# An encoder layer on eight cores: at two seams, the sum of the attention output's squares is taken two units later

## The chip, the cores and the metric

The kernel runs on all 8 cores of one Trainium2 chip. Each core computes 2048 of the 4 x 4096 tokens, half a sequence, and no core waits for another. The metric is the device time of the slowest core in microseconds. The median before is 1438.89 us.

The engines are named as in the profile: PE is TensorE (PEld its weight loads), ACT is ScalarE, DVE is VectorE, POOL is GpSimd, SP is SyncE. Each runs its own instruction list in order and waits on semaphores for the others.

## The reference

One encoder layer. The attention group and a recurrent group are normalised apart, concatenated and projected; then an MLP, a gated embedding and a last norm follow.

```python
h = x
hn = rms_norm(h, mix_norm[l])
z = hn @ w_in[l]
...
y_attn = block_attention(q, k, v)              # 8 query heads, 2 key/value heads, 4096 keys
...
y_lru = hr * jax.nn.gelu(xg)
y = jnp.concatenate([rms_norm(y_attn, attn_out_norm[l]), rms_norm(y_lru, lru_out_norm[l])], axis=-1)
h = h + y @ w_out[l]
m = rms_norm(h, mlp_norm[l]) @ w_up[l]
h = h + jnp.square(jax.nn.relu(m)) @ w_down[l]
gate = jax.nn.sigmoid((rms_norm(h, ple_norm[l]) @ w_ple_gate[l]).astype(jnp.float32)).astype(h.dtype)
h = h + gate * (p[l] @ w_ple_proj[l])
return rms_norm(h, final_norm)
```

The change touches `rms_norm(y_attn, ...)`: its sum of squares, when TensorE takes it.

## The kernel before

After input projections and the recurrent group comes the attention sweep: 256 slots (`PAIRS`), counted by `m`. In slot `m` PE issues the scores of the next slot (`qk(2m+2)` and `qk(2m+3)`, rows `ps<-QT,KT`), then multiplies this slot's exponentials by the values (`pv`, rows `ps<-PT,VX`), while ACT takes the exponentials (`exp`, rows `PT<-ps`). Sixteen slots make one head group of one block of 512 tokens, and four groups a block. After a group, DVE moves its sums out at the start of slot `m` = 16u+16 (`sums_out`, rows `dn<-ps`), takes four reciprocals in that slot and the next (`recip`), and at the end of the second one multiplies the output by them (rows `y<-y,dn`, 4 instructions). POOL then squares the result (`y_sq`, rows `ysq<-y`).

The rest of the layer, the tail, is cut into units for a block `tb` that are dealt into the same slots, so that they run beside the attention of later blocks. A unit has a part on PE, on DVE, and often on ACT or POOL. The unit kinds that matter here:

- `assq` (attention sum of squares): PE adds the four `ysq` tiles over the partitions (16 matmuls, rows `ps<-ysq,ones`); ACT takes logarithm and exponential (two rows `rra`, in `root`, behind a table load); DVE scales `y` by the result (4 rows `yan<-y,prm,rra`). The next block's first `out` unit waits for all four.
- `out`: the output projection of one column block (rows `ps<-GX,ring` and `ps<-yan,ring`).
- `pgate`: the gate's matmuls (32, rows `ps<-hb,ring`), DVE's move out of PSUM (`gz<-ps,rr`, L1278), ACT's tanh (`gz<-gz`). `proj`: 8 matmuls (rows `ps<-pb,WP`) and two DVE instructions (`gz<-gz,ps`, `H<-gz,H`, L1284).

`tail_units` (line 99) writes the order of a block's units, `late_units` (line 94) those of the previous block that come behind the next block's `assq`. `WINDOWS` (line 143) gives the first and the last slot for each block, and the loop under it deals the units over them in proportion to `COST`. The engines go through `SLOTS` and `todo` in this order: PE issues a slot's units behind `pv`, or ahead of it where `m % 16 == 0`; DVE does a slot's units ahead of `recip`; ACT does the units of slot `m - 1` behind slot `m`'s two exponentials, and a `pgate`'s tanh when it comes to the unit behind it.

Each unit's result lies in PSUM bank 6 or 7 in turn, in the order of the units. `bank_free` makes PE wait until the result two units earlier has been read: by DVE for `pgate`, `proj` and `out`, by ACT for `assq` (`EMPTIES`).

```python
if USE_BEFORE[k] >= 0:
    by, n = EMPTIED[USE_BEFORE[k]]
    e.wait_ge(s_fa if by == "a" else s_fd, n)
```

The seams are where block 0's tail meets block 1's (slots 125 to 134) and block 1's meets block 2's (slots 189 to 198). Block 3 and the end of block 2 run behind the sweep, from a list `LAST`.

Of the kernel before, what the change touches and what calls it, by code (L numbers as in the profile page):

```python
# [92 lines left out]

def late_units(tb):

    return [("pgate", tb, 6), ("proj", tb, 5), ("pgate", tb, 7), ("proj", tb, 6), ("proj", tb, 7)]


def tail_units(tb):

    us = [("assq", tb)]
    if 1 <= tb < 3:

        us += late_units(tb - 1)
        us += [("out", tb, d) for d in range(4)] + [("hssq", tb - 1, 2)] + [("out", tb, d) for d in range(4, 8)]
    else:
        us += [("gap", 4.3)] + [("out", tb, d) for d in range(8)]
    us += [("gap", 1.5)]
    for j in range(32):
        us += [("up", tb, j)]  # L110
        if 1 <= tb < 3 and j < 8:
            us += [("fin", tb - 1, j)]
        if j == (11 if 1 <= tb < 3 else 3):
            us += [("hssq", tb, 0)]
    us += [("down", tb, d, part) for d in range(8) for part in range(4)]
    us += [("gap", 3.0), ("hssq", tb, 1), ("pgate", tb, 0)]
    for d in range(1, 6):
        us += [("pgate", tb, d), ("proj", tb, d - 1)]
    if tb >= 2:
        us += late_units(tb) + [("gap", 2.5), ("hssq", tb, 2)]  # L120
    return us
# [5 lines left out]
def added(tb, k):  # L127

    return tb < 2 or (tb == 2 and k == 0)
# [9 lines left out]

PAIRS = NIT // 2  # L140
THIRD = tail_units(2)
CUT = THIRD.index(("down", 2, 5, 0))
WINDOWS = [([("lssq", tb_) for tb_ in range(4)], 20, 52), (tail_units(0), 67, 131), (tail_units(1), 131, 195), (THIRD[:CUT], 195, 256)]

SLOTS = [[] for _ in range(PAIRS)]
for us_, lo_, hi_ in WINDOWS:
    costs_ = [u_[1] if u_[0] == "gap" else 0.22 if u_[0] == "hssq" and added(*u_[1:]) else COST[u_[0]] for u_ in us_]
# [5 lines left out]

REST = [u_ for u_ in THIRD[CUT:] if u_[0] != "gap"]
FOURTH = [u_ for u_ in tail_units(3) if u_[0] != "gap"]
N_DOWN = sum(1 for u_ in REST if u_[0] == "down")
LAST = (REST[:8] + FOURTH[:1] + REST[8:N_DOWN] + FOURTH[1:5] + REST[N_DOWN:-1] + FOURTH[5:9] + REST[-1:] + FOURTH[9:])
# [1604 lines left out]
```

## Time and profile before

| | |
|---|---|
| median of 3 runs | 1438.89 us (1436.92 to 1589.04) |
| the profiled execution's own time | 1440.15 us |
| its span, slowest core (core 4) | 1438.6 us |
| spans of the eight cores | 1431.0 to 1438.6 us |
| mean granted TensorE clock, by core | 0.949 to 0.957 |
| PE busy | 86% of the span |
| ACT, DVE, POOL busy | 63%, 47%, 32% |

A timeline row gives start, length, engine, line, operation and count, and in brackets how long the engine sat idle before it and what ended that. Idle time of an engine that nothing waits for costs nothing. Matmul ends are modelled, so start-to-start distances are used for PE.

### The profile page before, as it was taken

Reading aid. Unit: us, or ns where it says so; the run is one execution under the profiler, and the core shown is the slowest. Engines: PE = TensorE matmul, PEld = TensorE weight load, DVE = VectorE, ACT = ScalarE, POOL = GpSimd, SP = SyncE. Lnnn points to the kernel's source line nnn. Section 1 sums busy time; section 2 is a strip of 40 time slices with the busy share of each in tenths; the row PEclk is TensorE's granted clock in tenths of the full one; section 3 lists DMA queues with packets and bytes.
Section 4 is the critical chain, followed back from the end, with each engine's and each line's share of the span. In section 5 each row is a group of like instructions: output and inputs, shape, how many; then the busy total and the mean of one; then the engine's idle time right before and its main releaser. Section 6 shows DMA issues by size and latency. Waiting matters only on the chain.

```text
span 1438.6 us, 35726 instructions; the slowest of 8 cores (1431.0 to 1438.6 us)
## 1 busy us (share of the span) xinstructions
PE 1234.6 (86%) x13643; PEld 520.0 (36%) x13688; DVE 681.6 (47%) x930; ACT 907.7 (63%) x1122; POOL 465.9 (32%) x461
## 2 busy tenths in 40 slices
PE   2899998747176778999998899999889999999995
PEld 1355553212022222444443343443334434444442
DVE  1578773798863323334125352331635422464226
ACT  4444566887999898756667765666787667330014
POOL 1456441111002202543123653222364321246314
PEclk9899999878689899999999999999999999999998
DMA  8523459999900060322221143423124242345431
GB/s 230 97 38 62 79 75 117 103 116 103 103 1 1 1 205 5 107 106 90 101 108 60 63 152 112 156 90 105 44 90 133 94 159 78 137 137 193 147 146 59
DMA packets 45235, 144.03 MB, mean 100 GB/s; under 512 B 13456, under 2 KB 22800, under 8 KB 34192
## 3 DMA queue, kind: packets, MB, share of 16 engines
q1 hardware_dynamic: 32480, 110.29, 22.6%
q0 software_dynamic: 12592, 31.46, 18.2%
q8 instruction: 115, 1.88, 0.5%
q14 instruction: 48, 0.39, 0.1%
HBM read 164.81 MB, written 29.36 MB: 135 GB/s over the span
## 4 chain that ended last, share of the span: by engine, by line
PE 67%; ACT 14%; issue 8%; DVE 8%; DMA 1%; POOL 1%; DVEq 0%; ACTq 0%; POOLq 0%
PE ps L665 66%; ACT PT L988 7%; ACT L995 2%; ACT lr L988 2%; DMA xT<-xT 1%; ACT la L988 1%; DVE y L1278 1%; DVE dn L1511 1%; DVE gz L1278 1%; DVE HF L1463 1%; DVE gz L1284 1%; POOL ylq L472 1%; DVE H L1284 1%; ACT winq L988 0%; ACT GX L988 0%
## 5 line engine op out<-in xcount | busy, mean ns | idle before, releaser
L988 ACT ACTIVATE PT<-ps,misc 128x1024 bf16<-128x1024 f32 x512 | 537.2, 1122 | 193.4 <-PE ps L665 193.4
L665 PE MATMUL ps<-hb,ring 128*32 128x512 bf16 (+1 forms) x3646 | 229.8, 384 | 7.6 <-DVE gz L1278 4.3
L665 PE MATMUL ps<-AT,ring 128*32 128x512 bf16 (+1 forms) x3033 | 232.6, 379 | 0.5 <-issue 0.2
L665 PE MATMUL ps<-QT,KT 64*128 64x512 bf16 x1024 | 173.1, 392 | 65.1 <-ACT PT L988 59.5
L665 PE MATMUL ps<-PT,VX 128*32 128x512 bf16 x3072 | 218.7, 391 | 0.9 <-DVE dn L1278 0.9
L472 POOL TENSOR_TENSOR AT<-rl 128x512 bf16<-128x512 f32 x128 | 137.5, 1077 | 166.0 <-DVE rl L1281 165.5
L1281 DVE TENSOR_SCALAR rl<-ps 128x512 f32<-128x512 f32 x128 | 88.2, 691 | 184.3 <-PE ps L665 179.4
L1278 DVE TENSOR_TENSOR gz<-ps,rr 128x512 f32<-128x512 f32 x64 | 44.2, 690 | 257.8 <-PE ps L665 255.2
L665 PEld LDWEIGHTS ps<-AT,ring 128*32 128x32 bf16 (+1 forms) x3040 | 106.3, 97 | 114.6 <-issue 1.1
L665 PEld LDWEIGHTS ps<-hb,ring 128*32 128x32 bf16 (+1 forms) x3648 | 103.9, 98 | 116.8 <-issue 18.6
L665 PEld LDWEIGHTS ps<-QT,KT 64*128 64x128 bf16 x1024 | 38.8, 94 | 200.1 <-issue 199.5
L665 PEld LDWEIGHTS ps<-PT,VX 128*32 128x32 bf16 x3072 | 60.4, 96 | 125.9 <-issue 96.7
L665 PE MATMUL ps<-xT,winf 128*128 128x512 bf16 x371 | 92.7, 393 | 11.0 <-DVE winf L1281 5.3
L472 POOL TENSOR_TENSOR sqn<-H 128x512 f32<-128x512 f32 x49 | 51.0, 1041 | 142.9 <-DVE H L1278 116.4
L665 PE MATMUL ps<-XR,dg 128*128 128x512 bf16 x317 | 82.2, 419 | 9.4 <-ACT la L988 8.4
L472 POOL TENSOR_TENSOR ysq<-y 128x512 bf16<-128x512 f32 x16 | 17.6, 1103 | 221.9 <-DVE y L1278 221.9
L988 ACT ACTIVATE hbl<-H,prm 128x512 bf16<-128x512 f32 x16 | 11.4, 721 | 105.9 <-DVE H L1278 105.9
L665 PE MATMUL ps<-xcb,wbd 128*128 128x512 bf16 x91 | 28.7, 421 | 49.7 <-ACT la L988 35.3
L665 PE MATMUL ps<-hbl,ring 128*128 128x512 bf16 x313 | 70.0, 379 | 0.4
L567 POOL CAST xcb<-xc 128x1024 bf16<-128x1024 f32 x16 | 27.2, 1697 | 126.2 <-DVE xc L1281 126.2
L665 PE MATMUL ps<-winq,xT 128*128 128x256 bf16 (+1 forms) x380 | 61.8, 311 | 0.7 <-ACT winq L988 0.3
L605 POOL TENSOR_TENSOR sumh<-sumh,sqn 128x512 f32<-128x512 f32 x42 | 54.1, 1289 | 6.0
(135 smaller groups left out, 1500.8 us busy)
## 6 DMA issues: line engine op xcount, KB each, us to landing
ring<-wbf SPq DMA_DIRECT2D x80, 1024.0 KB, 5.3
wbf<-wst POOLq DMA_DIRECT2D x20, 1024.0 KB, 99.0
H<-xT SPq DMA_DIRECT2D x4, 2048.0 KB, 12.2
xT<-xT POOLq DMA_DIRECT2D x7, 1024.0 KB, 8.7
out<-H SPq DMA_DIRECT2D x24, 256.0 KB, 7.7
wsq<-w_in SPq DMA_DIRECT2D x8, 384.0 KB, 6.0
wsf<-w_in SPq DMA_DIRECT2D x8, 256.0 KB, 8.8
wsg<-w_in SPq DMA_DIRECT2D x8, 256.0 KB, 10.3
```

The costliest lines, as they stand in the source:

```text
L472: return e.tensor_tensor(out=out, in0=in_, in1=in_, op=ALU.mult)
L567: e.tensor_copy(out=xcb[n % 4].full(), in_=xc[n % 4].full()).then_inc(s_xcb, 1)
L605: q.on(e.tensor_tensor(out=sum_h.full(), in0=sum_h.full(), in1=sq_n[d % 2].full(), op=ALU.add))
L665: return e.matmul(out, lhsT=lhsT, rhs=rhs, start=start, stop=stop)
L988: return e.activation(out=out, in_=in_, func=func, **kw)
L995: e.preload_act_table_set(TABLES[names[0]])
L1278: return e.tensor_tensor(out=out, in0=in0, in1=in1, op=op)
L1281: return e.tensor_scalar(out=out, in0=in0, scalar1=s1, scalar2=None, op0=op0)
L1284: return e.scalar_tensor_tensor(out=out, in0=in0, scalar=scalar, in1=in1, op0=op0, op1=op1)
L1463: e.tensor_tensor_scan(out=o_, data0=a_, data1=u_, initial=init, op0=ALU.mult, op1=ALU.add).then_inc(s_scan, 1)
L1511: q.on(e.reciprocal(out=d_.c(k * 128, (k + 1) * 128, np_=64), in_=d_.c(k * 128, (k + 1) * 128, np_=64)))
```

## The change

`late_units` loses `pgate 6` and `proj 5`, and `tail_units` keeps them with the block's own units. So at both seams they stand ahead of the next block's `assq` and no longer behind it. The two windows' common border moves from slot 131 to 132 and from 195 to 196, which deals `assq` to slot 132 (196) and moves a few other units by one slot. The number of instructions of every kind stays, save for one row of ACT (a split repeat). SP's list is unchanged, and so is `LAST`.

```diff
@@ -93,7 +93,7 @@
 def late_units(tb):
 
-    return [("pgate", tb, 6), ("proj", tb, 5), ("pgate", tb, 7), ("proj", tb, 6), ("proj", tb, 7)]
+    return [("pgate", tb, 7), ("proj", tb, 6), ("proj", tb, 7)]
@@ -114,7 +114,7 @@
     us += [("gap", 3.0), ("hssq", tb, 1), ("pgate", tb, 0)]
-    for d in range(1, 6):
+    for d in range(1, 7):
         us += [("pgate", tb, d), ("proj", tb, d - 1)]
@@ -140,7 +140,7 @@
-WINDOWS = [([("lssq", tb_) for tb_ in range(4)], 20, 52), (tail_units(0), 67, 131), (tail_units(1), 131, 195), (THIRD[:CUT], 195, 256)]
+WINDOWS = [([("lssq", tb_) for tb_ in range(4)], 20, 52), (tail_units(0), 67, 132), (tail_units(1), 132, 196), (THIRD[:CUT], 196, 256)]
```

The first seam's slots, before and after, are these (a unit is kind:block:index):

```
slot  before                         after
127   proj:0:0 pgate:0:2 proj:0:1    proj:0:0 pgate:0:2
128   pgate:0:3 proj:0:2             proj:0:1 pgate:0:3 proj:0:2
129   pgate:0:4 proj:0:3             pgate:0:4 proj:0:3
130   pgate:0:5 proj:0:4             pgate:0:5 proj:0:4
131   assq:1 pgate:0:6               pgate:0:6 proj:0:5
132   proj:0:5 pgate:0:7             assq:1 pgate:0:7
133   proj:0:6 proj:0:7 out:1:0      proj:0:6 proj:0:7 out:1:0
```

The second seam is the same 64 slots on, but that `out:2:0` moves from slot 198 to 197, behind `proj:1:7`, and the following `out` units by one.

PE at the first seam, the difference in its list (`hb,ring` is a `pgate`, `pb,WP` a `proj`, `ysq,ones` the `assq`, `QT,KT` the scores of the next slot):

```order
+L665 MATMUL ps<-hb,ring_201 32x512 x32
+L665 MATMUL ps<-pb,WP 32x512 x8
+L665 MATMUL ps<-QT_69,KT_53 128x512 x4
...
 L665 MATMUL ps<-ysq_86,ones 32x512 x4
...
-L665 MATMUL ps<-hb,ring_201 32x512 x32
-L665 MATMUL ps<-QT_69,KT_53 128x512 x4
...
-L665 MATMUL ps<-pb,WP 32x512 x8
 L665 MATMUL ps<-hb,ring_201 32x512 x32
```

`pgate 6`, `proj 5` and one slot's scores and values now stand ahead of the four `ysq` rows. Between `assq` and the `out` unit stand now only `pgate 7`, one slot of attention and two `proj`.

DVE at the same place (`gz_222<-ps` moves a `pgate` out of PSUM, the two L1284 rows behind it are a `proj`, `yan` is the scaling by the root):

```order
 L1284 SCALAR_TENSOR_TENSOR H_203<-gz_222,H_203 128x512
+L1278 TENSOR_TENSOR gz_222<-ps,rr_217 128x512
+L1284 SCALAR_TENSOR_TENSOR gz_223<-gz_223,ps 128x512
+L1284 SCALAR_TENSOR_TENSOR H_203<-gz_223,H_203 128x512
 L1284 SCALAR_TENSOR_TENSOR yan_213<-y_82,prm,rra 128x512
 L1284 SCALAR_TENSOR_TENSOR yan_214<-y_83,prm,rra 128x512
 L1284 SCALAR_TENSOR_TENSOR yan_215<-y_84,prm,rra 128x512
 L1284 SCALAR_TENSOR_TENSOR yan_216<-y_85,prm,rra 128x512
-L1278 TENSOR_TENSOR gz_222<-ps,rr_217 128x512
-L1284 SCALAR_TENSOR_TENSOR gz_223<-gz_223,ps 128x512
-L1284 SCALAR_TENSOR_TENSOR H_203<-gz_223,H_203 128x512
 L1278 TENSOR_TENSOR gz_223<-ps,rr_217 128x512
```

Behind the four `yan` rows stood the move of `pgate 6`; now it is that of `pgate 7`.

ACT at the same place (`PT` rows are exponentials, `rra` the root, `gz` a gate's tanh):

```order
+L988 ACTIVATE gz_222<-gz_222 128x512
+L988 ACTIVATE PT_78<-ps,misc 128x1024
+L988 ACTIVATE PT_79<-ps,misc 128x1024
 L995 ACT_TABLE_LOAD
 L988 ACTIVATE rra<-ps 128x512
 L988 ACTIVATE rra<-rra 128x512
-L988 ACTIVATE PT_78<-ps,misc 128x1024
-L988 ACTIVATE PT_79<-ps,misc 128x1024
-L995 ACT_TABLE_LOAD
-L988 ACTIVATE gz_222<-gz_222 128x512
...
 L988 ACTIVATE gz_223<-gz_223 128x512
```

The tanh of `pgate 6` and one more slot's two exponentials stand now ahead of the root. The table loads are as many as before.

## Rows read from the trace of the kernel before

**Rows 1.** The page's part 1: busy time of each engine.
```profile
PE 1234.6 (86%) x13643; PEld 520.0 (36%) x13688; DVE 681.6 (47%) x930; ACT 907.7 (63%) x1122; POOL 465.9 (32%) x461
```

**Rows 2.** The page's part 4: the chain that ended last, by engine.
```profile
PE 67%; ACT 14%; issue 8%; DVE 8%; DMA 1%; POOL 1%; DVEq 0%; ACTq 0%; POOLq 0%
```

**Rows 3.** Windows view: stretch, length, PE, PEld, DVE, ACT, POOL, clock, DMA, GB/s.
```profile
785.00:789.50 4.50, 0.93 (x18) 0.29 (x20) 4.39 (x6) 0.54 (x2) 1.55 (x2) 1.00 0.00 0
790.50:793.50 3.00, 3.00 (x32) 1.38 (x28) 0.00 (x0) 2.97 (x4) 2.21 (x2) 0.50 0.00 0
793.50:797.80 4.30, 2.17 (x32) 0.57 (x25) 3.46 (x6) 2.80 (x5) 0.00 (x0) 1.00 0.02 4
804.00:1030.00 226.00, 219.30 (x3501) 90.01 (x3496) 80.32 (x113) 148.38 (x155) 84.37 (x76) 0.99 0.33 111
...
1052.00:1330.00 278.00, 274.47 (x3250) 115.66 (x3257) 119.53 (x171) 152.15 (x163) 108.90 (x102) 1.00 0.38 128
```

**Rows 4.** Timeline view of PE at the first seam.
```profile
777.29 0.40 PE L665 MATMUL ps<-PT,VX 128*32 128x512 bf16 x4 [0.52 <-DVE dn L1278]
...
782.27 1.90 PE L665 MATMUL ps<-hb,ring 128*32 128x512 bf16 x32
784.00 0.60 PE L665 MATMUL ps<-pb,WP 128*32 128x512 bf16 x8
...
785.07 0.83 PE L665 MATMUL ps<-PT,VX 128*32 128x512 bf16 x12
789.47 1.35 PE L665 MATMUL ps<-ysq,ones 128*32 128x512 bf16 x16 [3.57 <-DVE gz L1284]
790.57 3.37 PE L665 MATMUL ps<-hb,ring 128*32 128x512 bf16 x32
793.87 0.61 PE L665 MATMUL ps<-QT,KT 64*128 64x512 bf16 x4
794.40 0.83 PE L665 MATMUL ps<-PT,VX 128*32 128x512 bf16 x12
...
797.83 1.91 PE L665 MATMUL ps<-hb,ring 128*32 128x512 bf16 x32 [2.16 <-DVE gz L1278]
...
802.63 1.05 PE L665 MATMUL ps<-GX,ring 128*32 128x512 bf16 x16 [0.73 <-DVE gz L1284]
```

**Rows 5.** Timeline view of DVE, POOL and ACT at the first seam.
```profile
775.66 0.69 DVE L1502 COPY dn<-ps 64x512 f32<-64x512 f32 x1
...
784.68 3.46 DVE L1278 TENSOR_TENSOR y<-y,dn 32x512 f32<-32x512 f32 x4
...
788.17 0.69 DVE L1278 TENSOR_TENSOR gz<-ps,rr 128x512 f32<-128x512 f32 x1
788.29 1.04 POOL L472 TENSOR_TENSOR ysq<-y 128x512 bf16<-128x512 f32 x1 [2.77 <-DVE y L1278]
...
788.96 0.63 ACT L988 ACTIVATE gz<-gz 128x512 f32<-128x512 f32 x1 [4.70 <-DVE gz L1278]
...
789.49 2.10 ACT L988 ACTIVATE PT<-ps,misc 128x1024 bf16<-128x1024 f32 x2
...
791.61 1.28 ACT L995 ACT_TABLE_LOAD   x1
...
792.91 0.60 ACT L988 ACTIVATE rra<-ps 128x512 f32<-128x512 f32 x1
...
794.34 2.74 DVE L1284 SCALAR_TENSOR_TENSOR yan<-y,prm,rra 128x512 bf16<-128x512 f32 x4 [4.08 <-ACT rra L988]
...
797.00 0.68 DVE L1278 TENSOR_TENSOR gz<-ps,rr 128x512 f32<-128x512 f32 x1
```

**Rows 6.** Timeline view of PE at the second seam.
```profile
1035.85 1.90 PE L665 MATMUL ps<-ysq,ones 128*32 128x512 bf16 x16 [3.64 <-DVE gz L1284]
...
1044.20 1.91 PE L665 MATMUL ps<-hb,ring 128*32 128x512 bf16 x32 [2.19 <-DVE gz L1278]
```

**Rows 7.** Timeline view of PE early in the sweep.
```profile
445.35 1.90 PE L665 MATMUL ps<-ylq,ones 128*32 128x512 bf16 x16 [2.23 <-POOL ylq L472]
```

## The prediction

> **What bounds the kernel now.** I read the page first: PE is busy for 86% of the span [rows 1] and holds 67% of the chain that ended last [rows 2]. The windows view then says where that holds: between the two seams PE is busy for 219.30 of 226.00 us, and after the second one for 274.47 of 278.00, at a granted clock of 0.99 and 1.00 of full speed [rows 3]. So in the sweep the time is PE's work plus its idle time, and a microsecond that PE loses or wins at a seam arrives at the end undiminished. The edit adds and removes no matmul, so only PE's idle time and its clock can change.
>
> The timeline of the first seam shows PE's idle time. It waits 3.57 us before `assq`, 2.16 us before `pgate 7` and 0.73 us before the first `out` [rows 4]; the second seam has 3.64 and 2.19 us at the first two places [rows 6]. The chain through the seam runs over the other engines, though [rows 5]. DVE multiplies `y` by the reciprocals from 784.68 to 788.14. Only behind this does it move `pgate 5` out of PSUM (to 788.86), while POOL squares `y` until 789.33. PE's `assq` starts at 789.47, 0.14 us behind the squares: the true releaser is `ysq`, and the row's "DVE gz L1284" is a neighbour. ACT, held in order by the tanh of `pgate 5` until 788.86, does tanh, two exponentials (to 791.59), table load, and two root instructions (from 792.91, done 794.2); DVE does four `yan` (794.34 to 797.08) and then moves `pgate 6` out at 797.00, for which PE's `pgate 7` waited until 797.83. In short, the seam lasts as long as `y` multiply, tanh, exponentials, root, `yan`, one move; PE's own work lies beside it.
>
> That has a consequence for the clock. In 790.50 to 793.50 the granted clock is 0.50, i.e. 1.2 GHz, right after the idle stretch; it is 1.00 again by 793.50 [rows 3]. The 32 matmuls of `pgate 6` take 3.30 us start to start, those of `pgate 5` 1.73 (0.054 each), and the 16 of `assq` 1.10 where 16 at 0.054 would be 0.87. The fall costs PE 1.57 + 0.23 = 1.8 us [rows 4]. But PE was finished with `pgate 6` at 793.9 and DVE could not move it out before 797.0 [rows 5], so this loss is hidden today.
>
> **The change, part by part.**
>
> *The deal at slots 127 and 128.* `proj 1` goes one slot later, so DVE takes the sums out ahead of it instead of behind it (`dn` copy at 775.66 today). PE's 0.52 us wait at 777.29 for that [rows 4, 5] can go. DVE does the same instructions up to the `y` multiply and is nearly full there, so the multiply starts only a little earlier: between 0 and 0.5 us, I take 0.2, so it ends at 787.95.
>
> *What replaces the `assq` wait.* Slot 131 now starts with `pgate 6`. It needs its bank, the one of `pgate 5`, and so DVE's move behind the `y` multiply: 787.95 + 0.69 = 788.6, plus 0.1 of semaphore. PE starts `pgate 6` at about 788.7. PE arrives at 785.7 as today (785.07 and 12 matmuls; the row's modelled end is 785.9). The stall is still there, 3.0 us instead of 3.57, with the `y` multiply as its cause. `proj 5` waits for `proj 4`'s move (789.3), which is over by then.
>
> *Does the clock fall?* After 3.57 and 3.64 us idle PE was granted half clock; after 2.16 and 2.19 us, 1.91 us for 32 matmuls say full clock [rows 4, 6]. But after 2.23 us early in the sweep 16 matmuls took 1.90 us, which is half clock [rows 7]. 3.0 us lies nearer to 3.57 than to 2.2, so I take a fall, with 1.8 us, and keep "no fall" as the other end.
>
> *The chain behind it.* Unlike today `pgate 6`'s matmuls are on the chain, slow clock and all. PE: 788.7 + 1.73 + 1.8 = 792.25. DVE moves it out 0.2 later: 793.15. ACT does its tanh (0.63): 793.85, then the two exponentials of this slot (2.10, which now stand ahead of the root): 795.9. Table load 1.28 to 797.2, root 0.60 and 0.63 with gaps of 0.1 to 798.6. `yan` 2.74 to 801.4. `pgate 7` is moved out only now: 802.05. Behind that `proj 6`'s first DVE instruction, 0.69 less an overlap of 0.1, to 802.6, and the first `out` may start at 802.7. Today it starts at 802.63 [rows 4]. The work ahead of it on PE is the same, so this comes to +0.1 us.
>
> *Where the stall goes.* PE meanwhile does `proj 5`, scores and values, `assq`, `pgate 7`, scores and values, `proj 6`, which brings it to about 798.4 (at 0.054 us a matmul 0.43 for a `proj`, 0.65 for the values, 0.87 and 1.73 for the other two, and 0.53 for the scores as in the rows: 5.83 us from 792.25, and about 0.3 for `assq`'s bank, which ACT frees at 797.85). Then `proj 7` needs `pgate 7`'s bank, free at 802.05. PE stands for 3.6 us. Queued behind it on PE are the first `out`, the next slot's scores, and so ACT's exponentials. Today this place has 2.16 and 0.73 us in two pieces.
>
> *A second clock fall.* 3.6 us is the length after which the clock fell at both seams today [rows 4, 6]. This time it falls on the `out` units and the attention behind them, in the stretch where PE is the bound [rows 3], with nothing to hide it: +1.8 us.
>
> *The sum.* Per seam +0.1 + 1.8 = +1.9 us. The second seam has the same instructions in the same places, except that its first `out` stands one slot earlier, with the scores and values behind it instead of ahead: no change in work. Two seams: +3.8 us. The other moved units (`up`, `down`, by one slot) keep their order and lie in a stretch with 97% PE; 0, at most 0.5 either way, since the waits there are 6.7 us in 226. The profiled execution took 1440.15 us (span 1438.6 and 1.55 around it), and would go to 1443.9. The median of the runs shown lies 1.26 below it, so 1438.89 + 3.8 = 1442.7; I give **1442.5**.
>
> *One rule of the Trainium skill.* The row for the table load has 1.28 us and the next instruction starts 1.30 behind its start [rows 5]. The page "ScalarE: Activation LUTs", section "What ACT_TABLE_LOAD costs", counts a switch as about 1283 ns of load plus a drain of about 1380 ns. By it the root would come 1.4 us later than I have it, and the seam would be longer by as much (+2.8 us for both, 1445.3 us, an estimate from that page). The trace shows no such gap today, so I give that a chance of 0.02.
>
> **The rivals.**
>
> *The first fall is spared (0.20).* With 3.0 us idle the clock stays up. Then the chain is 1.7 us shorter where exponentials rather than the gate hold ACT (exponentials of the slot before end 791.4, tanh 792.1, and on as above): the first `out` at 801.0, which is -1.6. The second stall stays 3.6 us, since PE is earlier too, and its fall costs 1.8: +0.2 per seam, 1439.3. If it is spared at one seam alone, 1441. For it: the full clock behind 2.16 us. Against it: rows 7.
>
> *The second fall is spared (0.15).* `proj 6` may be held closer to `proj 7` so that the stall breaks in two (`assq`'s bank is late by a few tenths only). +0.1 per seam: 1439.1. With both spared (0.05): -3.2, 1435.7.
>
> *The wait really goes (0.05).* This is what taking `assq` later would do if `ysq` were all that held PE: -3.57 - 3.64 = -7.2 us, 1431.7. Against it is the `y` multiply, which holds the bank of `pgate 5` as well [rows 5].
>
> *Longer (0.06).* The half clock after the second stall lasts through a second stretch as long: 1.8 us more per seam, up to 1446.3.
>
> *Slower by over 2% (0.02).* The clock stays at half after the second stall while PE, fed in small pieces, never recovers. It takes 28.8 us for 2%, so 57.6 us of half clock in both seams together, instead of about 3.4 each. Against it: at 793.50 it was back at 1.00, though PE was busy for only 2.17 of 4.30 us behind it [rows 3]. The time would be over 1467.7.
>
> *The sum as forecast* has the other 0.45 (with 0.02 for the page's rule).
>
> **How the numbers follow.** The likeliest case is 1442.5. From 1435.5 (both falls spared) to 1446.5 (longer) the range holds all but about 0.08, and takes in the bounds of the `y` multiply and the other slots (1 us). The differences are all far below 2% (28.8 us), about what a measurement of this kernel can tell from no change. Faster by over 2% has no case with a price: 0.01. Slower by over 2%: 0.02. Within 2%: 0.97.
>
> **What would show it.** In the profile of the changed kernel, PE's row `ps<-ysq,ones` has no wait, and `ps<-hb,ring` of `pgate 6` has one of about 3.0 us, ended by DVE's `gz` L1278. The row `ps<-pb,WP` of `proj 7` has a wait of about 3.6 us, ended by DVE's `gz` L1278, which stands right behind the `yan` rows. The granted clock is 0.50 in two stretches per seam, one behind each. From `y` multiply's start to the first `out` it is still 18 us. The forecast is wrong if the first stall is under 2 us, if the wait at `proj 7` is under 3 us, or if no half clock follows one of them; the total would then be 1439 or less.

## The result, and the profile after

The changed kernel takes 1444.12 us (median of 8 runs, 1441.77 to 1548.78) against 1438.83 for the kernel before in the same runs: ratio 1.0036, 95% interval 1.0026 to 1.0046. That is 5.2 us slower and well inside 2%. The long times at the upper end are executions in which the cores of one die or of both were granted a lower clock; the ratio is taken from the others. The forecast was 1442.5 us, 1435.5 to 1446.5. The profiled execution took 1444.31 us, span 1442.8 us on core 3.

The page's parts 1 and 4 of the changed kernel (after [rows 1, 2]):

```profile
PE 1240.2 (86%) x13688; PEld 520.6 (36%) x13688; DVE 683.6 (47%) x930; ACT 907.3 (63%) x1122; POOL 465.0 (32%) x461
...
PE 67%; ACT 13%; DVE 8%; issue 8%; DMA 2%; POOL 1%; DVEq 0%; ACTq 0%; SPq 0%; POOLq 0%
```

Nothing on the page tells the two kernels apart. (The trace of before lacks some matmul records, so PE's busy time is no evidence either.) The seam does. The timeline view of PE in the changed kernel, core 3, first seam; `pgate 0:2` starts 2.16 us later than on core 4 of before, so take 2.16 off to compare with [rows 4]:

```profile
787.61 0.83 PE L665 MATMUL ps<-PT,VX 128*32 128x512 bf16 x12
791.89 3.25 PE L665 MATMUL ps<-hb,ring 128*32 128x512 bf16 x32 [3.45 <-DVE gz L1278]
794.89 1.03 PE L665 MATMUL ps<-pb,WP 128*32 128x512 bf16 x8
...
797.05 1.04 PE L665 MATMUL ps<-ysq,ones 128*32 128x512 bf16 x16
797.91 1.90 PE L665 MATMUL ps<-hb,ring 128*32 128x512 bf16 x32
...
800.93 0.61 PE L665 MATMUL ps<-pb,WP 128*32 128x512 bf16 x8
804.91 0.61 PE L665 MATMUL ps<-pb,WP 128*32 128x512 bf16 x8 [3.37 <-DVE gz L1278]
805.72 1.72 PE L665 MATMUL ps<-GX,ring 128*32 128x512 bf16 x16 [0.19 <-issue]
807.18 1.96 PE L665 MATMUL ps<-yan,ring 128*32 128x512 bf16 x16
809.08 0.73 PE L665 MATMUL ps<-QT,KT 64*128 64x512 bf16 x4
```

`assq` (the `ysq` row) waits for nothing any more. `pgate 6` waits 3.45 us for DVE's move of `pgate 5`, and `proj 7` waits 3.37 us for the move of `pgate 7`. The first `out` starts at 805.72 - 2.16 = 803.56 against 802.63, and its 32 matmuls take 3.36 us, start to start, to the next row. The same 32 took 1.85 us in the kernel before (804.48 less 802.63, timeline view of PE, core 4, behind the last row of [rows 4]):

```profile
804.48 0.61 PE L665 MATMUL ps<-QT,KT 64*128 64x512 bf16 x4
```

DVE, POOL and ACT at the same place (timeline view, core 3; after [rows 5]):

```profile
780.60 1.59 DVE L1284 SCALAR_TENSOR_TENSOR H<-gz,H 128x512 f32<-128x512 f32 x1
...
787.57 3.46 DVE L1278 TENSOR_TENSOR y<-y,dn 32x512 f32<-32x512 f32 x4
791.05 0.69 DVE L1278 TENSOR_TENSOR gz<-ps,rr 128x512 f32<-128x512 f32 x1
...
795.26 0.69 DVE L1278 TENSOR_TENSOR gz<-ps,rr 128x512 f32<-128x512 f32 x1 [2.12 <-PE ps L665]
...
801.42 2.74 DVE L1284 SCALAR_TENSOR_TENSOR yan<-y,prm,rra 128x512 bf16<-128x512 f32 x4 [3.90 <-ACT rra L988]
804.08 0.68 DVE L1278 TENSOR_TENSOR gz<-ps,rr 128x512 f32<-128x512 f32 x1
```
```profile
780.36 1.28 POOL L605 TENSOR_TENSOR sumh<-sumh,sqn 128x512 f32<-128x512 f32 x1
```
```profile
796.04 0.63 ACT L988 ACTIVATE gz<-gz 128x512 f32<-128x512 f32 x1 [1.56 <-DVE gz L1278]
796.58 2.10 ACT L988 ACTIVATE PT<-ps,misc 128x1024 bf16<-128x1024 f32 x2
798.70 1.28 ACT L995 ACT_TABLE_LOAD   x1
799.99 0.60 ACT L988 ACTIVATE rra<-ps 128x512 f32<-128x512 f32 x1
```

The chain can be read row by row: `y` multiply, move of `pgate 5`, `pgate 6` on PE, its move at 795.26, tanh, two exponentials, table load, root, `yan`, the move of `pgate 7` at 804.08. The windows view (columns as in [rows 3]) shows both half clocks, each behind a stretch in which PE did nothing:

```profile
788.50:791.80 3.30, 0.00 (x0) 0.00 (x0) 3.23 (x6) 0.00 (x0) 0.63 (x1) 1.00 0.00 0
792.00:795.00 3.00, 3.00 (x36) 1.41 (x35) 1.03 (x2) 2.48 (x3) 1.78 (x3) 0.55 0.00 0
...
801.60:804.80 3.20, 0.00 (x0) 0.00 (x0) 3.20 (x6) 1.72 (x2) 0.00 (x0) 1.00 0.70 292
805.50:808.50 3.00, 2.81 (x34) 1.31 (x32) 2.12 (x3) 1.26 (x2) 2.05 (x2) 0.57 0.00 0
```

**A ruler for the seams.** The rows `ps<-sumb,ones` are the sums of squares of blocks 0 to 2; the distance from the one in slot 125 (189) to the one in slot 136 (201) is the length of a seam, and does not depend on what a core did ahead of it. (In e1 and e2 below the same units stand one slot earlier and one slot later.) On core 0 of the changed kernel (timeline view of PE) the first seam runs from 758.89 to 810.44, which is 51.55 us:

```profile
758.89 0.40 PE L665 MATMUL ps<-sumb,ones 128*32 128x512 bf16 x4 [0.81 <-POOL sumb L607]
...
810.44 0.39 PE L665 MATMUL ps<-sumb,ones 128*32 128x512 bf16 x4
```

In the kernel before, core 0, it is 759.07 to 808.34, or 49.27. All eight cores, read in the same way:

| | first seam | second seam |
|---|---|---|
| before | 49.27 to 49.29 | 50.67 to 50.78 (one 52.26) |
| changed | 51.53 to 51.84 on six cores, 49.90 and 49.94 on two | 52.97 to 53.62 |

The one 52.26 is core 4 of before: there `pgate 0` of the second seam takes 3.41 us from start to start and not 1.84, an extra half clock ahead of the multiply. So a single core can carry 1.6 us that are not the change's, and the medians of the eight cores are the safer figures: 49.28 to 51.57 and 50.69 to 53.49, that is +2.3 and +2.8 us.

The two cores at 49.9 are those whose granted clock did not fall behind the stall at `proj 7`. So they split the first seam's loss: +0.65 us up to that stall, its own length included, and +1.65 us by the half clock behind it.

Two stretches outside the seams change as well. From the first seam's end to the second one's start it is 193.04 us before and 193.76 changed, on the cores without an extra half clock in it: +0.7 us. From the second seam's end to the last values of the sweep it is about 168.9 us before and 168.5 changed, on all cores: -0.4 us. Together: 2.3 + 2.8 + 0.7 - 0.4 = 5.4 us, against 5.2 measured.

### The profile page after: what moved, and what is told of

Its sections match the earlier page's. It is cut to its first block, busy times and chain, and to the rows that moved or that the text cites. A ratio compares the mean times of both kernels' runs of the same rounds, so it can differ in the third digit from the quotient of the medians.

```text
span 1442.8 us, 35771 instructions; the slowest of 8 cores (1434.1 to 1442.8 us)
## 1 busy us (share of the span) xinstructions
PE 1240.2 (86%) x13688; PEld 520.6 (36%) x13688; DVE 683.6 (47%) x930; ACT 907.3 (63%) x1122; POOL 465.0 (32%) x461
## 4 chain that ended last, share of the span: by engine, by line
PE 67%; ACT 13%; DVE 8%; issue 8%; DMA 2%; POOL 1%; DVEq 0%; ACTq 0%; SPq 0%; POOLq 0%
PE ps L665 66%; ACT PT L988 6%; ACT L995 2%; ACT lr L988 2%; ACT la L988 1%; DMA xT<-xT 1%; DVE y L1278 1%; DVE dn L1511 1%; DMA tabS<-ropeS 1%; DVE H L1284 1%; DVE HF L1463 1%; DVE gz L1278 1%; DVE gz L1284 1%; POOL ylq L472 1%; ACT GX L988 0%
## 5 line engine op out<-in xcount | busy, mean ns | idle before, releaser
L665 PEld LDWEIGHTS ps<-xT,winf 128*128 128x128 bf16 x384 | 37.4, 101 | 51.0 <-issue 16.7
```

The costliest lines, as they stand in the source:

```text
L665: return e.matmul(out, lhsT=lhsT, rhs=rhs, start=start, stop=stop)
```

## The experiments

Each kernel ran against the kernel before on the same chip. e1 to e4 ran on one chip (the kernel before takes 1438.80 us there), e5 to e8 on a second (1438.03), e9 to e12 on a third (1454.58, since four of its cores were granted a lower clock). Times are medians; the changed kernel is 1444.1, with the ratio 1.0036. Where chips differ, the ratios are compared and not the times. Cuts in a diff are marked by three dots.

**e1, the order alone** (the changed kernel with the old borders).

```diff
-... (tail_units(0), 67, 132), (tail_units(1), 132, 196), (THIRD[:CUT], 196, 256)]
+... (tail_units(0), 67, 131), (tail_units(1), 131, 195), (THIRD[:CUT], 195, 256)]
```

> pgate 6 and proj 5 stand ahead of assq as in the changed kernel, but the windows keep their border at slots 131 and 195. Theory (the chain y multiply, root, yan, move of pgate 7 paces the seam, and the half clock behind the second stall is what costs): the wait before the ysq matmuls is back (3.5 us or more, since they wait for the y multiply again), the wait of about 3.3 us at proj 7 stays because pgate 7 is still moved behind yan, and a half clock follows it: 1443 to 1446 us. Rival (the new deal of the slots, with its longer DVE stretch, costs the time): without it the kernel is back near 1439 us.

Measured: 1438.43 us, ratio 1.0001 (0.9992 to 1.0010). My theory missed and the rival's number came out. PE on core 0 (timeline view):

```profile
787.34 1.59 PE L665 MATMUL ps<-ysq,ones 128*32 128x512 bf16 x16 [3.92 <-DVE gz L1284]
788.68 3.12 PE L665 MATMUL ps<-hb,ring 128*32 128x512 bf16 x32
...
795.70 0.61 PE L665 MATMUL ps<-pb,WP 128*32 128x512 bf16 x8 [2.16 <-DVE gz L1278]
796.50 1.05 PE L665 MATMUL ps<-GX,ring 128*32 128x512 bf16 x16 [0.19 <-issue]
```

Against the kernel before, this edit moves the units ahead of each seam one slot earlier (`pgate 5` stands in slot 129, `pgate 6` in 130), where the change as a whole moves only some twenty units; `assq` keeps slot 131. Here `assq` stands right at the stall of the `y` multiply, so ACT goes straight to the root, and the slow matmuls of `pgate 7` lie beside root and `yan`. In the first seam the wait at `proj 7` is 2.16 us, or less, and no half clock follows it: 49.67 us on all cores. The 1.59 us row of `H` is in this kernel as well (DVE, core 0, 775.59), so it alone does not cost 5 us either.

The second seam is not as even: 50.68 to 50.71 us on three cores, 52.24 to 53.83 on five. On cores 1, 5 and 7 it loses 1.6 us ahead of the multiply; on cores 1, 4 and 6 a half clock follows the wait at `proj 7`, which is only 2.31 to 2.38 us there (core 4, timeline view; the granted clock is 0.59 from 1042.60 to 1045.60):

```profile
1041.65 0.61 PE L665 MATMUL ps<-pb,WP 128*32 128x512 bf16 x8 [2.38 <-DVE gz L1278]
...
1043.49 1.96 PE L665 MATMUL ps<-yan,ring 128*32 128x512 bf16 x16
```

The kernel before and e1 issue `assq` in slot 131, where PE stalls for the multiply; the changed kernel and e2 (below) issue it in slot 132, one behind the stall. That is what the two fast kernels share against the two slow ones. The borders move other units too, so these two runs alone do not prove it; e8 tests the same reading from the side of the multiply.

**e2, the windows alone** (the reverse: old order, new borders).

```diff
-... (tail_units(0), 67, 131), (tail_units(1), 131, 195), (THIRD[:CUT], 195, 256)]
+... (tail_units(0), 67, 132), (tail_units(1), 132, 196), (THIRD[:CUT], 196, 256)]
```

> The old order of the units, only the windows' border one slot later. Theory: assq no longer waits, the y multiply holds up a pgate's bank by about 3 us instead, and the yan rows hold pgate 6's move as before, so pgate 7 waits; with less work of PE between assq and that wait it is 3 us or longer and draws a half clock: 1442 to 1445 us. Rival (the two units' place ahead of assq is what costs): 1439 us, as before the change.

Measured: 1444.81 us, ratio 1.0044 (1.0029 to 1.0059). PE on core 0 (timeline view):

```profile
785.71 3.01 PE L665 MATMUL ps<-hb,ring 128*32 128x512 bf16 x32 [3.11 <-DVE gz L1278]
790.81 1.04 PE L665 MATMUL ps<-ysq,ones 128*32 128x512 bf16 x16
798.52 1.91 PE L665 MATMUL ps<-hb,ring 128*32 128x512 bf16 x32 [3.21 <-DVE gz L1278]
803.33 1.05 PE L665 MATMUL ps<-GX,ring 128*32 128x512 bf16 x16 [0.74 <-DVE gz L1284]
```

The shift of the windows by one slot carries the whole loss. `assq` waits for nothing, and two stalls stand one behind the other, as in the changed kernel. The first draws a half clock on every core. Behind the second one the clock of the first seam fell on cores 3 and 4 (waits of 3.31 and 3.55 us, seams of 52.87 and 53.09) and not on the other six (3.21 to 3.25 us, 51.11 to 51.16). So the total is that of the changed kernel, but its pieces are not quite the same.

**e3, the small moves undone.** `SLOTS` of the changed kernel, with the two `proj` units back in their old slots:

```diff
+SLOTS[128].remove(("proj", 0, 1))
+SLOTS[127].append(("proj", 0, 1))
+SLOTS[193].remove(("proj", 1, 2))
+SLOTS[192].append(("proj", 1, 2))
```

> The changed kernel, but proj 1 of block 0 goes back from slot 128 to 127 and proj 2 of block 1 from 193 to 192, as they stood before the change; everything else is the changed kernel's. Theory: the 1.59 us row of H at the seam (0.69 otherwise) comes from POOL working beside it at this deal; with the old deal the y multiply starts 0.5 to 0.9 us earlier, the first stalls go from 3.45 and 4.08 to about 3.0 and 3.2 us, and the time falls by 1 to 1.8 us against the changed kernel (1442.5 us); the half clocks behind the stall at proj 7 stay. Rival (the deal is harmless, PE arrives earlier as well): 1444 us, with stalls as in the changed kernel.

Measured: 1441.87 us, ratio 1.0019 (1.0008 to 1.0030), 2.2 us less than the changed kernel (2.4 by the ratios). The first stalls are 3.12 and 3.17 us. DVE on core 0 (timeline view) has no long `H` left:

```profile
777.64 0.69 DVE L1288 SCALAR_TENSOR_TENSOR H<-gz,H 128x512 f32<-128x512 f32 x1
...
783.76 3.46 DVE L1282 TENSOR_TENSOR y<-y,dn 32x512 f32<-32x512 f32 x4
```

So `proj 1` in slot 128 made DVE's `H` start while POOL's `sumh` add was running (780.60 and 780.36 in the changed kernel), and it took 1.59 us instead of 0.69. Counted from the start of the seam the multiply starts at 20.52 us here, as before the change (20.51), against 21.24 in the changed kernel. On six cores the first seam also had no half clock behind the first stall of 3.10 to 3.12 us (one at the second stall instead), and is 49.44 to 49.48 us; on the other two it was the other way round, 48.98 and 49.11 us. In the second seam the long `H` is there in the kernel before as well (1.59 us on core 4), and undoing the move changes less: 53.49 to 53.14 us.

**e4, the second stall filled.** Matmuls with zero weights are added to an accumulator of the attention, so that no value changes.

```diff
+FILL = {}
+for t_ in (0, 1):
+    FILL[USE["proj", t_, 7]] = 44
...
+            def keep_busy(n):
+                for i in range(n):
+                    mm(PS(4, 0, [[1, 512]], p0=32 * (i % 4), np_=32), zer.full(), QT[2].c(0, 512), False, False)
...
             def bank_free(k):
+                if k in FILL:
+                    keep_busy(FILL[k])
```

> The changed kernel with 44 matmuls of zero weights (added to an accumulator of the attention, so that nothing changes in value) ahead of proj 7's wait at both seams: PE is busy for 2.4 of the 3.3 us. Theory (the half clock behind this stall is exposed): proj 7 starts when it did, no half clock follows, each seam is about 1.65 us shorter: 1440.8 us. Rival (the half clock there is hidden by ACT and DVE as it was before the change): 1444 us although the clock stays up.

Measured: 1440.36 us, ratio 1.0008 (0.9998 to 1.0018). PE and its windows on core 0:

```profile
799.88 2.55 PE L671 MATMUL ps<-QT,zer 128*32 128x512 bf16 x44
802.94 0.62 PE L671 MATMUL ps<-pb,WP 128*32 128x512 bf16 x8 [0.52 <-DVE gz L1289]
803.75 1.05 PE L671 MATMUL ps<-GX,ring 128*32 128x512 bf16 x16 [0.19 <-issue]
```
```profile
802.90:806.00 3.10, 2.86 (x44) 1.13 (x44) 2.11 (x4) 1.89 (x2) 1.51 (x2) 1.00 0.02 5
```

The clock stays at 1.00 and the seams are 49.64 to 49.98 and 51.82 to 52.12 us, about 1.8 and 1.6 less (medians). So the half clock at `proj 7` is exposed, and the rival is out. A caveat for e4, e5, e6, e10 and e12: the zero tile moves the other tiles by 64 bytes, and e4, e5 and e6 are about 0.3 us shorter ahead of the first seam (from the first scores to the seam 374.0 against 374.3 us on the quickest cores). The totals of e5, e10 and e12 fell by more than their seams and this explain, 1.5 us or more; the cause stays open. For these kernels the lengths of the seams are the evidence, the total is not.

**e5, both stalls filled** (48 more ahead of `pgate 6`).

```diff
+FILL = {}
+for t_ in (0, 1):
+    FILL[USE["pgate", t_, 6]] = 48
+    FILL[USE["proj", t_, 7]] = 44
```

> The changed kernel with 44 matmuls of zero weights ahead of proj 7's wait and 48 ahead of pgate 6's wait, at both seams. Theory (since the change pgate 6's matmuls are on the chain through the seam, so their half clock is exposed as well): no half clock at either stall, each seam another 1.6 us shorter than with the second stall filled alone (1440.4 us): 1437.2 us. Rival (the first half clock is hidden, as it was before the change): 1440.4 us.

Measured: 1434.87 us, ratio 0.9984 (0.9975 to 0.9992). The seams are 48.85 to 48.88 and 50.30 to 50.40 us. By the medians of e4 and e5 the first half clock is worth 0.9 us of the first seam and 1.6 of the second. It is exposed too, in the first seam by less than the 1.6 us expected.

**e6, the kernel before with its first stall filled.**

```diff
+FILL = {}
+for t_ in (0, 1):
+    FILL[USE["assq", t_ + 1]] = 48
```

> The kernel before with 48 matmuls of zero weights ahead of assq's wait at both seams. Theory (before the change the half clock behind that stall is hidden, since DVE cannot move pgate 6 out until the yan rows are through): the clock stays up, but the time stays within 0.5 us of the kernel before, 1438.8 us. Rival (a half clock costs PE its 1.8 us wherever it falls): 3.6 us less, 1435.2 us.

Measured: 1440.17 us, ratio 1.0012 (1.0003 to 1.0021). Both guesses missed: keeping the clock up did not help, and made the kernel slower by a little more than the interval. The seams show it clearly: the first grew from 49.3 us to between 50.6 and 52.0, the second from 50.7 to between 51.8 and 54.3. PE on core 6 (timeline view):

```profile
789.10 1.05 PE L671 MATMUL ps<-ysq,ones 128*32 128x512 bf16 x16 [0.99 <-DVE gz L1295]
789.96 1.91 PE L671 MATMUL ps<-hb,ring 128*32 128x512 bf16 x32
...
797.45 3.23 PE L671 MATMUL ps<-hb,ring 128*32 128x512 bf16 x32 [3.56 <-DVE gz L1289]
```

With a fast `pgate 6` PE arrives earlier at `pgate 7` and waits 3.56 us there, not 2.16, since `yan` does not end sooner. Behind 3.56 us the clock falls, and this fall is not covered. In the kernel before the slow matmuls filled the second wait and so kept it short.

**e7, `pgate 7` moved out ahead of `yan`** on DVE.

```diff
+def dve_order(us):
+    if len(us) > 1 and us[0][0] == "assq" and us[1][0] == "pgate":
+        return [us[1], us[0]] + us[2:]
+    return us
...
-                for u in SLOTS[m] if m < PAIRS else []:
+                for u in dve_order(SLOTS[m]) if m < PAIRS else []:
```

> The changed kernel, but DVE moves pgate 7 out of PSUM ahead of the four yan rows, not behind them. Theory (proj 7 waits for pgate 7's bank only because its move is queued behind yan): the wait at proj 7 goes, and the first out waits for yan and proj 6 instead, about 3.0 us, starting 0.8 us earlier than in the changed kernel; with a half clock behind it 1442.5 us, without one 1439.3. Rival (the exponentials and the root on ACT hold proj 7, the place of the move does not matter): 1444 us.

Measured: 1441.06 us, ratio 1.0022 (1.0013 to 1.0031), 2 us less than the changed kernel by the ratios. `proj 7` no longer waits, so its wait was the queue on DVE, and the rival is out. The first `out` waits instead (PE, core 0, timeline view, first and second seam):

```profile
798.42 1.05 PE L672 MATMUL ps<-GX,ring 128*32 128x512 bf16 x16 [2.95 <-DVE gz L1291]
...
1042.54 1.90 PE L672 MATMUL ps<-GX,ring 128*32 128x512 bf16 x16 [3.69 <-DVE gz L1291]
```

In the first seam no half clock followed on five cores, which waited 2.91 to 2.95 us (seam 49.3), and one did on three, which waited 3.00 to 3.34 (51.0 to 51.3). In the second one followed on all (53.2 to 53.5).

**e8, the `y` multiply one slot later** (slots 130 and 194, behind the move of `pgate 5`).

```diff
+                late = m in (130, 194)
...
+                    if m in (129, 193):
+                        recip(m // 16 - 1, 3, False)
+                    elif late:
+                        multiply(m // 16 - 1)
```

In slot 129 (193) the last reciprocal now comes without the multiply.

> The changed kernel, but at the two seams DVE multiplies y by the reciprocals one slot later, behind the move of pgate 5 (slots 130 and 194). Theory (the first stall is the y multiply ahead of that move): pgate 6 does not wait, assq waits for ysq about 2.7 us instead, the first out starts about 2 us earlier, the stall at proj 7 and its half clock stay: 1440 us. Rival (something else holds PE there, as the reciprocals or ACT): the wait at pgate 6 stays and the time is 1444 us or more.

Measured: 1436.61 us, ratio 0.9992 (0.9983 to 1.0002), 6.3 us less than the changed kernel by the ratios. The seams are 48.69 and 50.12 us, which is 2.9 and 3.4 less. PE on core 0 (timeline view):

```profile
782.54 1.90 PE L665 MATMUL ps<-hb,ring 128*32 128x512 bf16 x32
...
787.67 1.05 PE L665 MATMUL ps<-ysq,ones 128*32 128x512 bf16 x16 [1.36 <-DVE gz L1284]
...
796.03 0.61 PE L665 MATMUL ps<-pb,WP 128*32 128x512 bf16 x8 [3.56 <-DVE gz L1278]
```

`pgate 6` waits for nothing, `assq` waits 1.36 us, and the stall at `proj 7` stays with its half clock. The first stall was the `y` multiply ahead of the move, and with it goes its half clock, which I had not counted in the expectation (1440).

The last four ran on the third chip. Their ratios have wide intervals, and the seams are those of cores 0 to 3, whose clock was not lowered.

**e9, the same later multiply in the kernel before** (the diff of e8, put on the kernel before).

> The kernel before (assq ahead of pgate 6, old windows) with the y multiply one slot later at both seams. Theory (assq's slot and the y multiply belong together: with assq still in slot 131 the later multiply lengthens assq's own wait to about 5.5 us, but ACT's exponentials are through by then, so yan ends at nearly the same time): 1438.5 to 1440 us, no gain. Rival (the later multiply alone is worth the 7.5 us that it gave to the changed kernel): 1431 us.

Measured: ratio 0.9996 (0.9965 to 1.0026), no gain that can be measured; seams 48.9 and 50.3 us on most cores, 0.4 each less than before. `assq` waits 4.62 us, `pgate 7` only 0.74 (core 0). So the later multiply gives its large gain only where `assq` stands a slot later too, and the rival is out.

**e10, later multiply and the stall at `proj 7` filled** (e8 with `FILL` for `proj 7` as in e4).

> The changed kernel with the y multiply one slot later and 44 matmuls of zero weights ahead of proj 7's wait. Theory (with the first stall gone one half clock per seam is left, at proj 7, worth 1.7 us each): 1436.6 - 3.4 = 1433.2 us. Rival (that half clock is now hidden): 1436.6 us.

Measured: ratio 0.9950 (0.9930 to 0.9970). Seams 47.05 and 48.48 us, 1.65 less each than e8 (48.69 and 50.12): one half clock, as expected.

**e11, e8 and e7 together.**

> The changed kernel with the y multiply one slot later and pgate 7 moved out ahead of yan, no filling. Theory: the first out starts 0.8 us earlier per seam than with the later multiply alone, after about 3.0 us of waiting, and the half clock comes or not: 1435.0 us with it, 1431.6 without. Rival (the order on DVE does not matter): 1436.6 us.

Measured: ratio 0.9981 (0.9964 to 0.9998). Seams 48.03 and 49.82 us, 0.3 to 0.65 less than e8 where 0.8 was expected. The first `out` waits 3.34 and 3.69 us, and a half clock follows.

**e12, e11 with 40 zero matmuls ahead of the first `out`.**

> As the run before, with 40 matmuls of zero weights ahead of the first out's wait at both seams. Theory: no half clock, the first out 0.8 us earlier: 1431.6 us, the fastest of all. Rival (busy PE lengthens something else, as it did when the first stall of the kernel before was filled): 1433 us or more.

Measured: ratio 0.9938 (0.9914 to 0.9962), the best of all. Seams 46.45 and 48.3 us, together 5.2 us shorter than before the change. The total fell by more than that, 5.5 to 12.5 us by the interval; the rest falls under the caveat of e4.

## Why the prediction was right, point by point

*The deal, "the multiply starts only a little earlier, I take 0.2"*: missed. It started 787.57 - 2.16 = 785.41, which is 0.73 later than before. This is the term that was mis-sized. I counted DVE's instructions at their usual lengths, and one took 1.59 us beside a POOL add. e3 shows it. In the second seam the multiply starts 0.26 us later than before, counted from the seam's start (21.37 against 21.11, core 0).

*"The stall is still there, 3.0 us"*: there, of the named cause (e8), but 3.45 us, and 4.08 in the second seam. I had taken the second seam for a copy of the first. With `proj 2` back in its old slot the second seam's stall is 3.17 us (e3), so most of the extra length came from that move as well.

*"I take a fall, with 1.8 us"*: it fell on all cores in both seams. But from `pgate 6`'s start to `proj 5`'s start were 3.00 us, not 3.53; part of the half clock lay on rows off the chain. e4 and e5 put its price at 0.9 and 1.6 us of a seam; the rival "the first fall is spared" had counted 1.7 us for each.

*The chain*: right in order and nearly in size. From the multiply's start to the first `out` it took 18.15 us; I had written 18. The sum for the first `out`, +0.1 us, was +0.93 by the late multiply.

*Where the stall goes, 3.6 us at `proj 7`*: 3.37 us, and e7 shows that it is the queue on DVE behind `yan`.

*"A second clock fall, +1.8 us"*: 1.65 us by the two cores without it, 1.6 to 1.8 us by e4, 1.65 by e10. On those two cores (1 and 7, first seam) the waits of 3.16 and 3.11 us drew none, which by the prediction's own list would have been a sign against it; on all others, and in the second seam, it came.

*The sum*: +3.8 forecast, +5.2 measured. The seams gave +2.3 and +2.8 where I had +1.9 each. The stretch between them gave +0.7, of which I had allowed 0.5, and the one behind them -0.4. Between the seams two waits of PE are new. In slot 176 a `down` unit has moved out from ahead of the values, and PE now reaches them 0.40 us before DVE's `dn` row is through; the other is 0.17 us for a `rl` row (changed kernel, core 0, timeline view of PE):

```profile
959.18 0.40 PE L665 MATMUL ps<-PT,VX 128*32 128x512 bf16 x4 [0.40 <-DVE dn L1278]
```

No run tests that stretch alone. So the range held, but not because every term did: the mechanism at the seams was the forecast one, the multiply's term was off by 0.9 us in the first seam and the moved units by 0.7, and the 0.4 us gained behind the seams, which the forecast did not have, was luck. The chances given to the cases add up to 0.98 and not to 1.

*The rule on table loads*: in the changed kernel the root starts 1.29 us behind the start of its table load (798.70 and 799.99), and the exponentials ahead of the load end at 798.68. The 1.4 us more of the Trainium skill's page "ScalarE: Activation LUTs", section "What ACT_TABLE_LOAD costs", do not show here.

*Which part does it* I had not foreseen. The prediction did not separate the new order from the new borders. By e1 the new order without the new borders costs nothing that can be measured, and by e2 the new borders without the new order cost it all.

## What to carry to other kernels

When a wait is moved away from an instruction, look for what it was overlapping with. Here one stall covered both the late multiply and the start of the root, and a slot between the two set them in series. A half clock behind a stall costs nothing while another engine's chain is longer, and can even keep the next wait short; price it only after asking which rows lie on the chain. An instruction can take longer beside another engine's instruction, so a deal moved by one slot can change lengths as well as order, and a sum of usual lengths is a lower bound.

## What the runs showed of the hardware that was not expected

- DVE's `H<-gz,H`, with two inputs from SBUF, took 1.59 us instead of 0.69 when it started 0.24 us into a POOL add with two inputs from SBUF (1.28 us); with the add elsewhere it was 0.69 again (e3). It is no accident of one row: at the seams of all the kernels here, on cores 0, 3, 4 and 6, the rows of `H` that started 0.23 to 0.25 us into such an add took 1.57 to 1.61 us.
- The length of a wait alone does not say whether a half clock follows. Behind 2.31 to 2.38 us one followed on three cores (e1, second seam), behind 2.85 to 2.95 us none on twelve (e2 and e3, second seam, and e7, first seam). Behind 3.10 to 3.12 us, in the first seam, none followed on six cores of e3, and one did on its other two and on all of e2. Behind 3.19 to 3.25 us one followed on cores of the changed kernel and none on six of e2. Behind 3.45 to 4.69 us it always fell in the rows read, behind 2.2 us or less at the seams never.
- Keeping TensorE at full clock through a stall made the seams longer, by 1.3 us and more (e6).
